# Three of 31 depthwise taps moved from TensorE to VectorE, ahead of the matmuls, in the same PSUM bank

## The diff under test

The last three taps (28, 29 and 30), which were the eighth round of matmuls, are computed by VectorE from the unshifted `u`: one multiplication by the weight of its partition and two multiply-adds, written as float32 into the PSUM bank of the convolution. This is issued for tile i-1 behind each `t1_group` of tile i, so its bank is pinned from there on. The matmuls of the seven other rounds then add to what is in the bank (no start flag). In the last round of the loop that has a convolution there is no `t1_group`, and it runs its 8 rounds as before, so 31 of the 32 tiles change. The weights come as a new small input, `cbk`, halved once on the chip.

```diff
@@ -180,6 +180,7 @@
     bada_d = nc.dram_tensor("b_ada", [1, 3 * D], F32, kind="ExternalInput").ap()
     badaT_d = nc.dram_tensor("badaT", [128, 16], F32, kind="ExternalInput").ap()
     win_d = nc.dram_tensor("w_in", [D, INC], F32, kind="ExternalInput").ap()
+    cbk_d = nc.dram_tensor("cbk", [128, 12], F32, kind="ExternalInput").ap()
     ca_d = nc.dram_tensor("caT", [128, 4 * KA], F32, kind="ExternalInput").ap()
     wsel_d = nc.dram_tensor("wsel", [128, 4 * 4 * NQ], F32, kind="ExternalInput").ap()
     cbb_d = nc.dram_tensor("cbbT", [128, 4], F32, kind="ExternalInput").ap()
@@ -215,6 +216,7 @@
         badaT = sb("badaT_sb", [128, 2, 8], F32)
         ngT = sb("ngT_sb", [128, 8], F32)
         caT = sb("caT_sb", [128, 4 * KA], F32)
+        cbk = sb("cbk_sb", [128, 12], F32)
         cbb = sb("cbb_sb", [128, 4], F32)
         lng = sb("lng_sb", [128, 4], F32)
         lnb = sb("lnb_sb", [128, 4], F32)
@@ -363,7 +365,7 @@
             mod_load(n)
         a_load(0)
         for t, d, key in ((ngT, ng_d, "ngT"), (badaT, badaT_d.rearrange("p (t k) -> p t k", t=2), "badaT"),
-                          (wsel, wsel_d.rearrange("p (j g q) -> p j g q", j=4, g=4), ("sq", 2)), (cbb, cbb_d, "cbb"), (caT, ca_d, "caT"),
+                          (wsel, wsel_d.rearrange("p (j g q) -> p j g q", j=4, g=4), ("sq", 2)), (cbb, cbb_d, "cbb"), (caT, ca_d, "caT"), (cbk, cbk_d, "cbk"),
                           (lng, lng_d, "lng"), (lnb, lnb_d, "lnb")):
             small_load(t, d, key)
         bank_m, bkey_m = PB.next(pin=True)
@@ -429,6 +431,7 @@
         T.op("vector", lambda e: e.tensor_copy(out=cbs[:], in_=bank_cb[:, 0:4]), reads=[bkey_cb], writes=["cbs"])
 
         def build_conv_w():
+            T.op("vector", lambda e: e.tensor_scalar(out=cbk[:], in0=cbk[:], scalar1=0.5, scalar2=None, op0=ALU.mult), reads=["cbk"], writes=["cbk"])
             for j in range(4):
                 T.op("vector" if j % 2 == 0 else "gpsimd", lambda e, j=j: e.tensor_tensor(
                     out=WC[:, j].rearrange("p g q c -> p (g q) c"),
@@ -588,14 +591,28 @@
                    for g in range(4) for k4 in range(4)]
             T.dma_batch("sync", fns, [("u", slot)], Xkeys, "xfill")
 
-        def conv_b(j):
+        def conv_last(i, j):
+
             bank, bkey = PB.next(pin=True)
-            for q in range(NQ):
+            u = u_sb[i % 2]
+            w = lambda k: cbk[:, 3 * j + k:3 * j + k + 1]
+            T.op("vector", lambda e: e.tensor_scalar(out=bank[:], in0=u[:, j, 28:28 + NT], scalar1=w(0), scalar2=None, op0=ALU.mult),
+                 reads=[("u", i % 2), "cbk"], writes=[bkey])
+            for k in (1, 2):
+                T.op("vector", lambda e, k=k: e.scalar_tensor_tensor(out=bank[:], in0=u[:, j, 28 + k:28 + k + NT], scalar=w(k), in1=bank[:],
+                                                                     op0=ALU.mult, op1=ALU.add),
+                     reads=[("u", i % 2), "cbk", bkey], writes=[bkey])
+            return bank, bkey
+
+        def conv_b(j, begun=None):
+            bank, bkey = begun or PB.next(pin=True)
+            nq = NQ - 1 if begun else NQ
+            for q in range(nq):
                 for g in range(4):
                     T.op("tensor", lambda e, q=q, g=g: e.matmul(
                         bank[32 * g:32 * g + 32, :], lhsT=WC[:, j, g, q, :], rhs=X[:, j, g, 4 * q:4 * q + NT],
-                        start=(q == 0), stop=(q == NQ - 1), tile_position=(0, 32 * g)),
-                        reads=[("WC", j)] + Xkeys, writes=[bkey], signal=(q == NQ - 1 and g == 3))
+                        start=(q == 0 and not begun), stop=(q == nq - 1), tile_position=(0, 32 * g), skip_group_check=bool(begun)),
+                        reads=[("WC", j)] + Xkeys, writes=[bkey], signal=(q == nq - 1 and g == 3))
             zb, zkey = sqr.next(pin=True)
             T.op("scalar", lambda e: e.activation(out=zb[:], in_=bank[:], func=AF.Copy), reads=[bkey], writes=[zkey])
             return {"j": j, "bank": bank, "bkey": bkey, "zb": zb, "zkey": zkey}
@@ -719,20 +736,20 @@
                 fin_q.append({"xbuf": xbuf, "xkeys": xkeys, "n": xn, "r": row0 + sub * 128, "c": cur["eidx"] % 8, "step": 0})
                 cur["eidx"] += 1
 
-        def conv_phase(k, nxt):
+        def conv_phase(k, nxt, begun):
 
             if nxt is not None:
                 a_modulate(nxt)
             if k is None:
                 return {}, None
-            c0 = conv_b(0)
-            c1 = conv_b(1)
+            c0 = conv_b(0, begun[0])
+            c1 = conv_b(1, begun[1])
             ln_center(c0)
             table_of(AF.Ln, 0)
-            c2 = conv_b(2)
+            c2 = conv_b(2, begun[2])
             ln_center(c1)
             ln_var(c0)
-            c3 = conv_b(3)
+            c3 = conv_b(3, begun[3])
             ln_center(c2)
             ln_var(c1)
             ln_rstd(c0)
@@ -784,9 +801,12 @@
                 if ntiles > 1:
                     a_load(1, [("w_in", 2, 7)])
                 gate_loads([("w_in", 3, 7)])
+            begun = [None] * 4
             if cur_ok:
                 for j in range(4):
                     t1_group(i, j)
+                    if i >= 1:
+                        begun[j] = conv_last(i - 1, j)
                     if 1 <= i < ntiles - 1:
                         a_square(i + 1, j)
                 if 1 <= i < ntiles - 1:
@@ -816,7 +836,7 @@
                     conv_a(i - 1, 2 + j)
             if i == 0:
                 cur["mm"] = None
-            hooks, left = conv_phase(i - 1 if 1 <= i <= ntiles else None, i + 1 if i + 1 < ntiles else None)
+            hooks, left = conv_phase(i - 1 if 1 <= i <= ntiles else None, i + 1 if i + 1 < ntiles else None, begun)
             if 1 <= i <= ntiles and tile_first[i - 1]:
                 fold = fold_gate(tile_seq[i - 1], i % 2)
                 fold[0]()
@@ -865,6 +885,7 @@
         "w_in": f(np.asarray(w_in)[0]),
         "caT": f(np.asarray(conv_a_w)[0].reshape(KA, 4, 128).transpose(2, 1, 0).reshape(128, 4 * KA)),
         "wsel": _wsel(np.asarray(conv_b_w, dtype=np.float32)[0]),
+        "cbk": f(np.asarray(conv_b_w)[0][28:31].reshape(3, 4, 128).transpose(2, 1, 0).reshape(128, 12)),
         "cbbT": f(np.asarray(conv_b_b)[0].reshape(4, 128).T),
         "lngT": f(np.asarray(ln_g)[0].reshape(4, 128).T),
         "lnbT": f(np.asarray(ln_b)[0].reshape(4, 128).T),
```

## What the kernel has to compute

```python
def mixer_layer(x, c, ...):                       # x (B, L, 1024), c (B, 1024)
    mod = silu(c) @ w_ada + b_ada
    shift, scale, gate = split(mod, 3)
    h = rmsnorm(x, norm_g) * (1 + scale) + shift
    p = h @ w_in                                  # 1024 -> 3584
    a_in, a_b, a_c, a_z, b_v, b_g, b_z = split(p) # 512 channels each
    y_a = a_b * dwconv(a_c * a_in, conv_a_w) * silu(a_z)            # 3 taps
    u = b_v * sigmoid(b_g)
    u = dwconv(u, conv_b_w) + conv_b_b                              # 31 taps, per channel
    y_b = silu(head_layernorm(u, ln_g, ln_b)) * silu(b_z)           # over groups of 64 channels
    return x + gate * (concat([y_a, y_b]) @ w_out)
# then a final rmsnorm; 8 sequences of 8192 rows and 32 of 2048
```

## The kernel as it stood

| | before |
|---|---|
| median of 3 runs (range) | 2375.08 us (2374.80 to 2375.59) |
| profiled execution: its own time, span of the slowest core | 2376.0 us, 2373.2 us |
| TensorE (PE) busy | 2322.2 us, 98% |
| VectorE (DVE) busy | 1225.3 us, 52% |
| ScalarE (ACT) busy | 1056.8 us, 45% |
| GpSimd (POOL) busy | 563.0 us, 24% |
| chain that ended last, PE's share | 96%, of which the 31-tap matmuls (L595) 9% |
| mean granted TensorE clock, cores 0 to 7 | 0.990 to 0.997 of 2.4 GHz |

### Profiler output for the unedited kernel

One profiled execution on the slowest core, in us unless ns is written; L12 is line 12 of the kernel. 1 busy time (PEld: TensorE's weight loads), 2 busy tenths in 40 slices (PEclk: granted clock), 3 DMA queues, 4 the chain that ended last, 5 costly groups with the idle time before them and its releaser, 6 DMA issues.

```text
span 2373.2 us, 42556 instructions; the slowest of 8 cores (2369.6 to 2373.2 us)
## 1 busy us (share of the span) xinstructions
PE 2322.2 (98%) x13766; PEld 1030.4 (43%) x13766; DVE 1225.3 (52%) x1967; ACT 1056.8 (45%) x1794; POOL 563.0 (24%) x514
## 2 busy tenths in 40 slices
PE   5999999999999999999999999999999999999997
PEld 1444444444444444444444444444444444444442
DVE  0245554554554555544555644555544554545547
ACT  1244345444354444354444354444454444454444
POOL 5114221211221211221211521215221242223203
PEclk9999999999999999999999999999999999999998
DMA  9945654445554445655446745456645655646444
GB/s 236 218 109 155 162 131 140 130 113 136 162 128 143 125 111 143 162 127 144 126 109 179 207 125 146 119 163 177 162 120 142 172 142 153 162 118 204 110 128 170
DMA packets 274565, 350.54 MB, mean 148 GB/s; under 512 B 144392, under 2 KB 217264, under 8 KB 273328
## 3 DMA queue, kind: packets, MB, share of 16 engines
q1 hardware_dynamic: 266736, 340.49, 53.1%
q0 software_dynamic: 7616, 7.34, 2.2%
HBM read 185.73 MB, written 67.13 MB: 107 GB/s over the span
## 4 chain that ended last, share of the span: by engine, by line
PE 96%; DMA 1%; SPq 1%; issue 1%; DVE 1%; POOL 0%; ACT 0%; POOLq 0%; DVEq 0%; ACTq 0%
PE pb L521 63%; PE pb L710 18%; PE pb L595 9%; PE pb L505 2%; PE pb L605 2%; PE pb L613 1%; DMA w_out_sb<-w_ada 1%; SPq L294 0%; DMA xb<-x 0%; SPq L349 0%; PE pb L358 0%; PE pb L486 0%; DVE xb L678 0%; POOL yT L633 0%; SPq L308 0%
## 5 line engine op out<-in xcount | busy, mean ns | idle before, releaser
L521 PE MATMUL pb<-hT,w_in_sb 128*128 128x512 bf16 x6944 | 1505.1, 379 | 0.6 <-PE pb L486 0.2
L521 PEld LDWEIGHTS pb<-hT,w_in_sb 128*128 128x128 bf16 x6944 | 679.3, 98 | 820.9 <-issue 3.1
L710 PE MATMUL pb<-w_out_sb,yT 128*128 128x512 bf16 x2048 | 462.0, 382 | 3.8 <-POOL yT L633 3.4
L673 POOL TENSOR_TENSOR rsE<-msE,mhalf 128x1 f32<-128x1 f32 x128 | 70.1, 548 | 1131.0 <-DVE msE L671 1128.9
L710 PEld LDWEIGHTS pb<-w_out_sb,yT 128*128 128x128 bf16 x2048 | 200.1, 98 | 246.1 <-issue 20.7
L553 DVE TENSOR_TENSOR t<-pb,tp 128x512 bf16<-128x512 f32 x128 | 88.9, 694 | 324.1 <-ACT xs L314 293.4
L576 DVE SCALAR_TENSOR_TENSOR tp<-t,caT_sb,tp 128x512 f32<-128x512 bf16 x256 | 230.1, 899 | 28.0 <-DVE tp L573 0.9
L623 DVE SCALAR_TENSOR_TENSOR pb<-pb,cbs,tp 128x512 f32<-128x512 f32 x128 | 96.8, 756 | 285.4 <-PE pb L613 216.2
L595 PE MATMUL pb<-X,WC 128*32 128x512 bf16 x4096 | 238.6, 380 | 0.0
L532 DVE SCALAR_TENSOR_TENSOR u<-tp,pb 128x512 bf16<-128x512 f32 x128 | 88.4, 691 | 273.7 <-PE pb L521 261.2
L633 POOL TENSOR_TENSOR yT<-tp,gb 128x512 bf16<-128x512 f32 x128 | 155.3, 1214 | 242.4 <-ACT tp L630 242.3
(11 more groups left out here) (89 smaller groups left out, 1379.4 us busy)
## 6 DMA issues: line engine op xcount, KB each, us to landing
xb<-x SPq DMA_DIRECT2D x252, 512.0 KB, 8.2
X<-u SPq DMA_DIRECT2D x512, 135.0 KB, 2.9
y<-xb SPq DMA_DIRECT2D x124, 512.0 KB, 3.6
X<-w_out SPq DMA_DIRECT2D x20, 512.0 KB, 6.8
w_in_sb<-w_in POOLq DMA_DIRECT2D x28, 256.0 KB, 16.6
yT<-w_ada SPq DMA_DIRECT2D x6, 1024.0 KB, 10.9
w_out_sb<-w_ada SPq DMA_DIRECT2D x6, 1024.0 KB, 15.2
yT<-w_out SPq DMA_DIRECT2D x10, 512.0 KB, 7.7
```

Source lines behind the costliest of these rows:

```text
L521: T.op("tensor", lambda e, bank=bank, kc=kc: e.matmul(bank[:], lhsT=w_in_sb[:, kc, col0:col0 + 128], rhs=hT[:, kc, :], start=(kc == 0), st ...
L710: T.op("tensor", lambda e, bank=bank, kc=kc, sub=sub, h=h: e.matmul(bank[:], lhsT=yT[:, kc, sub * 128:(sub + 1) * 128], rhs=w_out_sb[:, kc ...
```

## On the chip

Run time went down by 1.1%.

The changed kernel takes 2348.36 us (median of 4 runs, 2347.58 to 2349.30) against 2375.18 us for the kernel before beside it: 26.8 us less, a ratio of 0.9886 with a 95% interval of 0.9873 to 0.9899. The predicted 2350 us lies 1.6 us above it.

What follows compares the result with a forecast made beforehand. The prediction took TensorE to bound the kernel, busy for 98% of the span: 2375.1 us, less 26.3 us for the matmuls taken out, plus 1 us allowed, gives 2350 us, with a range of 2345 to 2361 us.

Steps and rivals of the forecast that it cites:

- TensorE bounds the kernel: Whole span: TensorE is busy for 98% of it, so matmuls taken from its queue shorten it if feeding engines keep up.
- A round is worth 0.212 us: Convolution on TensorE: 31 tiles of four blocks lose one round each, 124 x 0.212 = 26.3 us less.
- VectorE's 2.2 us for each block: VectorE: one multiplication and two multiply-adds per block, about 2.2 us, fit the 2.76 us gaps between products of `t1_group`.
- What follows is delayed by about 2.2 us and catches up: After `t1_group`: conv_a and `b2_a` products slip about 2.2 us, absorbed by 2.74 us idle; four banks left give 5 us.
- About 1 us for shorter spaces on ScalarE and one more small load: Allowance of 1 us: less time for ScalarE's work between shorter blocks, and one more small load at the start.
- The other side: GpSimd stretches VectorE's operations, banks free late, TensorE waits over 1 us per block of 124, near 2385 us; slower: chance 0.05.

## Afterwards

### Why the prediction was right

The cause of the 26.8 us is the work taken out of TensorE's queue, 124 rounds of four matmuls side by side, and nothing else that shows. (A round is one step of the 31-tap convolution; `t1_group` and `b2_a` are the second and the last of the four groups of the input projection, and their products on VectorE free the PSUM banks that TensorE asks for next.) With the eighth round put back and VectorE's three taps kept, a tile lasts 71.45 us, as in the kernel before; with seven rounds and no taps on VectorE it lasts 70.59 us, as in the changed kernel (70.60 us). So the round is the whole difference, 0.86 us in a tile, and VectorE's 280 us are the part without a price.

**TensorE bounds the kernel, so a shorter queue shortens the span.** Right. It held 96% of the chain before and holds 95% after, while VectorE's share of busy time rose from 52% to 63%.

**A round is worth 0.212 us, 26.3 us in all.** Right, and 1% small: the tiles give 0.861 / 4 = 0.215 us, 26.7 us for 124 rounds. The step divided the busy time of a block by its rounds after taking off one matmul, and where two blocks follow each other their ends overlap, which makes a block look shorter. The mean of 0.233 us for each round, busy time by rounds, would have been 28.9 us, too much: it counts the 0.38 us of the last matmul's length in every block, most of which runs beside the next work. What counts is the distance between starts. The Trainium skill, "TensorE: Matmul & The Clock Gate", section "Back-to-back issue gap", gives N / 2.4 + 2.5 ns for an isolated matmul at the full clock, which is 215.8 ns for 512 columns, and says that a stream of weight loads and matmuls runs closer together, at about 131 ns. This trace is such a stream, and it agrees with the first figure and not with the second: plain matmuls of 512 columns stand 0.216 us apart. A whole round takes 0.215 us, so that four matmuls in the four column groups take the time of one.

**VectorE's 2.2 us for each block fit the gap behind each product of `t1_group`.** Right. They measured 2.25 us busy; the idle time before the next product fell by 2.37 us, from 2.76 to 0.39 us, and the products kept their 3.45 us. One term of the 2.2 us came out near by luck: the 0.69 us taken for the multiplication is the mean of operations into SBUF between 0.47 and 1.35 us, most of them at 0.48 us, while the new one writes into PSUM and took 0.744 us.

**What follows is delayed by about 2.2 us and catches up; the four banks left leave 5 us.** Right, and this is what carries the change, more than the gap. The first product of `b2_a` ends 23.2 us after the first of `t1_group` starts, 1.8 us later than in the kernel before (21.4 us), and before the last one VectorE still stands idle for 0.98 us. In the kernel before, where VectorE waits for that bank, TensorE is done with it 20.7 us after the same start and asks for it again three banks of eight matmuls, 5.2 us, later: at 25.9 us. With a fourth operation in each block the gap was overrun; where the product ended by 25.2 us TensorE did not wait, and in the eight of 29 tiles where it ended at 25.4 to 25.8 us TensorE began on the bank 0.06 to 0.41 us late. So the bank has to be free at about 25.4 us, and some 2.2 us were to spare. With the three operations done twice the bank came late: a tile grew by 8.39 us, the kernel took 2611.25 us, and TensorE's waits named these products of VectorE.

**About 1 us for shorter spaces on ScalarE and one more small load.** Not needed. ScalarE's idle time before its copy of the last block in a tile fell from 0.84 to 0.41 us, so it still waits for TensorE there. TensorE's waits for ScalarE in the convolution and its norm were 3.4 us before and 3.4 us after, on a core whose trace has all its records. The first matmuls of the input projection start 48.88 us into the span before and 48.90 us after, so the added load costs nothing there. That microsecond and the 0.4 us of the round's size are the distance between the predicted sum, 2349.8 us, and 2348.4 us.

**The other side: GpSimd stretches VectorE's operations, and TensorE waits over 1 us per block, near 2385 us.** It did not come: the 124 multiplications took 744 to 747 ns and the 248 multiply-adds 754 to 758 ns. Its sum was wrong as well: 124 blocks at 1 us each would end near 2474 us, and 2385 us takes 0.28 us a block.

How far the times part a free VectorE from one that costs 2 us: the 95% intervals of the two halves are wider than that. Their medians speak for a free one: with the eighth round put back the kernel took 0.3 us less than the kernel before and not 2 us more, and without VectorE's taps 25.6 us less and not 28.9 us. The tiles decide it: 18 of them last 1286.16 us before and with the round put back, 1270.66 us in the changed kernel and 1271.27 us without VectorE's taps. What stays open is why a few tiles of each trace are up to 0.3 us longer than the others.

### What to carry to other kernels

When one engine bounds the kernel, price the work taken from it by the distance between starts of its instructions, not by their busy time divided by their number. For the work given to another engine, its share of the span says little: look for the first buffer that the bounding engine will ask for again, and count how late the other engine may come to it. Here that was some 2.2 us in a tile of 70.6 us, although VectorE was idle for 37% of the span. One more operation in each block used up that margin, and twice the added work turned a gain of 26.8 us into a loss of 234 us (2611.25 - 2377.5).

### What the runs showed of the hardware

The granted clock was a second price of a late buffer. In the run with VectorE's operations done twice, TensorE's clock averaged 0.76 for the 7 us behind a wait of 4.19 us, and 24 matmuls took 7.03 us instead of 5.35 us (6.62 to 8.29 us in 28 tiles, behind waits of 3.84 to 4.63 us); behind a wait of 1.94 us in the same tile it stayed at 1.00, and 48 matmuls took their usual 10.52 us. A multiplication of 512 bf16 values into PSUM took 744 ns on VectorE, while the same form into SBUF in the other convolution took 480 ns where nothing stretched it.
